# The second norm's road to the first expert pair: output halves in another order, scores in two bands, the normed x gathered before its weight and bias

## The chip, the cores and the metric

The kernel runs on one core of a Trainium2 chip. The metric is the device time of one execution in microseconds. The five engines of the core (TensorE for matmuls, VectorE, ScalarE, GpSimd, SyncE, which issues most DMAs) run their own instruction streams and wait for one another on semaphores.

## The reference, cut to what matters

One decoder layer, 256 tokens of width 1024, all in float32. The change lies between the end of cross attention and the mixture of experts:

```python
x = layer_norm(DN_ALPHA * x + memory_cross_attention(x, mem, w_cq[l], w_ckv[l], w_co[l]), ln2_g[l], ln2_b[l])
x = layer_norm(DN_ALPHA * x + moe_ffn(x, w_router[l], router_bias[l], w_exp_gu[l], w_exp_down[l],
                                      w_sh_gu[l], w_sh_down[l]), ln3_g[l], ln3_b[l])
# inside moe_ffn
scores = jax.nn.sigmoid(jnp.dot(t, w_router))          # 64 experts, 8 groups
choice = scores + router_bias
grp_score = jnp.sum(lax.top_k(grp, 2)[0], axis=-1)     # grp: choice by group
_, top_g = lax.top_k(grp_score, TOP_GROUPS)            # 4 groups of 8
_, idx = lax.top_k(jnp.where(emask, choice, -jnp.inf), TOP_K)   # 8 experts a token
gu = t @ w_sh_gu                                       # the shared expert
y = (jax.nn.silu(gu[:, :SHARED_FF]) * gu[:, SHARED_FF:]) @ w_sh_down
```

A layer norm is a subtraction of the mean and a division by the deviation, and then a weight and a bias for each of the 1024 columns. The kernel computes an expert only for the tokens that chose it.

## The kernel before

The tokens are two blocks of 128 (`t` = 0, 1). All products up to cross attention are made of weights that are cut in a rounded part and a rest (`w_hi`, `w_lo`), three matmuls for one. ScalarE rounds (line 668), VectorE makes the rest (line 966).

The cross attention's output product, `co`, is 8 outputs of 128 tokens by 256 columns in the order `t = k % 2`, column block `c = k // 2`, so the last but one output ends block 0 and the last one block 1. VectorE adds each to `xres` and takes statistics (lines 1210, 1212). After the fourth column block of a token block it has mean and variance (`variance`), ScalarE gives the root (line 826), and `normalise` (line 1221) leaves the normed x in `xres`, without weight and bias.

TensorE then turns (transposes) the 8 blocks of 128 columns of each token block (`turn`, line 1725) and fills the time to the next one with 13 matmuls whose result nobody reads (`keep_warm`, line 1570). ScalarE and VectorE leave the turned x in `x2T` with weight and bias (lines 866 and 1277). `x2T` feeds the router's scores (line 1773, 64 experts by 256 tokens), and the shared expert's product `sh` (4 outputs, line 1563). The scores go through a sigmoid, are turned back (line 1780), and VectorE chooses experts (lines 1290 to 1317) up to `sel`. TensorE counts `sel` (line 1790), VectorE makes from the counts the slots and the 0/1 matrices `onehot` (line 1343).

Meanwhile weight and bias are applied to `xres` itself, token block 0 on VectorE (lines 1236, 1237) and block 1 on GpSimd. The result is cut into `x2h` and `x2l` (lines 876 and 1285).

`gather` is four matmuls (lines 1805 to 1810): 128 columns of x, by `onehot`, give those columns of the tokens of 8 experts, 64 slots each. Eight of them make the input `xg` of the first 8 experts, in one of two buffers. ScalarE leaves the even ones from PSUM to SBUF (line 892), VectorE the odd ones (line 1372).

The expert loop has 32 pairs. A pair is `gate_up` (line 1856), `scatter` of the pair before (line 1845), `turn_onehot` (1866), one `gather` for the next 8 experts into bank `S[1]`, `turn_h` (1873), a second `gather` into `S[0]`, and `down` (1880). ScalarE's order in a pair is: silu of `h` (895), leave of the gather in `S[1]` (898), leave of the turned h, `hT` (901), which `down` waits for, and the two `yh` (907). The last four pairs have no gathers, since all 8 groups are then made. SyncE brings the experts' weights into 8 places of 2 MB, each in two halves of 1 MB (line 515), when `gate_up` or `down` has freed a place. Place 6 has its second half where `xres` lies. It was loaded once `x2l` was done (`split_l`).

Of the kernel before, what the change touches and what calls it, by code (L numbers as in the profile page):

```python
# [21 lines left out]
F32 = mybir.dt.float32  # L22
# [6 lines left out]
P = 128  # L29
SEQ = 256  # L30
# [53 lines left out]

OUT0, CHUNK0, DONE = {}, {}, []
for _k, _m, _c in STREAM:
    OUT0[_k], CHUNK0[_k] = sum(m for k, m, _ in STREAM[:len(OUT0)]), len(DONE)
    for _q in range(_m * _c):
        DONE.append(OUT0[_k] + (2 * (_q // 2) + 2 if _k in TOKEN_MAJOR else _q // _c + 1))
# [46 lines left out]
def layer_kernel(nc, small, rows, lnp, xT_in, memT_in, x_in, wdense, wstream, wshd, out):  # L136
    ctx = ExitStack()
    with ctx:
# [30 lines left out]
        neg_lam = tiny("neg_lam", [P, 1])  # L169
        lam_tmp = tiny("lam_tmp", [P, 64])  # L170
# [16 lines left out]
        dead_end = at  # L187
        bn = tiny("bn", [P, TB, 4, 6])
# [93 lines left out]
        wsd = sb("wsd", [P, 2, D], G)  # L282
        x2h = sb("x2h", [P, TB, D], Z, F32R)
        x2l = sb("x2l", [P, TB, D], Z + 8 * KIB, F32R)
# [57 lines left out]
        ln2_g, ln2_b = cs[:, C_LN2:C_LN2 + KB], cs[:, C_LN2 + KB:C_LN2 + 2 * KB]  # L342
# [135 lines left out]
        norm_pool = sem("norm_pool")  # L478
# [21 lines left out]
        def _(sp):  # L500
# [63 lines left out]
            sp.wait_ge(split_l, 2)  # L564
            expert_halves(6, 6)
# [29 lines left out]
            for t in range(TB):  # L595
                sp.wait_ge(ln_done, TB + 1 + t + 1)
# [5 lines left out]
        def _(pool):  # L602
# [37 lines left out]
            pool.wait_ge(xhat_done, 2)  # L640
            pool.wait_ge(ln_ld, 32)
            pool.wait_ge(xt_mm, 8)
            nc.gpsimd.tensor_tensor(xres[:, 1, :], xres[:, 1, :], ln2[:, 0, :], ALU.mult).then_inc(norm_pool, 1)
            pool.wait_ge(norm_pool, 1)
            nc.gpsimd.tensor_tensor(xres[:, 1, :], xres[:, 1, :], ln2[:, 1, :], ALU.add).then_inc(norm_pool, 1)
            pool.wait_ge(norm_pool, 2)
            pool.wait_ge(ln_done, TB + 1)
# [10 lines left out]
        def _(act):  # L658
# [164 lines left out]
            def norm_sqrt(which):  # L823
                for t in range(TB):
                    act.wait_ge(ln_var, TB * which + t + 1)
                    nc.scalar.activation(rstd[:, t:t + 1], rvar[:, t:t + 1], ACT.Sqrt).then_inc(ln_sqrt, 1)
# [8 lines left out]
            norm_sqrt(0)  # L835
# [25 lines left out]
            norm_sqrt(1)  # L861

            for t in range(TB):
                act.wait_ge(xt_mm, 4 + 2 * t + 1)
# [1188 lines left out]
```

## Time and profile before

| what | value |
|---|---|
| median of 3 runs | 1029.14 us (1027.52 to 1029.41) |
| the profiled execution | 1028.95 us |
| its span, first to last instruction | 1026.7 us |
| around the span | 2.25 us |
| TensorE busy | 997.2 us, 97% of the span |
| mean granted clock of TensorE | 0.993 |

Times in rows are microseconds from the start of the span. A busy TensorE says that instructions were in it, not that it ran at its peak. A row's bracket tells how long the engine was idle ahead of it and what ended that.

### The profile page before, as it was taken

What the parts mean: (1) busy time and instruction counts of PE and PEld (TensorE: products, weight loads), DVE (VectorE), ACT (ScalarE), POOL (GpSimd) and SP (SyncE); (2) the same over time, 40 slices, a digit from 0 to 9 for tenths busy, and PEclk for the clock granted to TensorE, in tenths of its full rate; (3) what the DMA queues carried; (4) which work ended last, traced back from release to release, by engine and by line L of the source; (5) the groups of instructions that cost most, each with busy time, mean ns of one, the idle gap of its engine ahead of it and who ended that gap; (6) DMA issues with size and microseconds to landing.
All of it is one profiled execution on the core that took longest, in us unless ns stands there. A gap on an engine that the chain in (4) does not pass through costs nothing.

```text
span 1026.7 us, 15465 instructions
## 1 busy us (share of the span) xinstructions
PE 997.2 (97%) x6376; PEld 714.2 (70%) x6377; DVE 524.5 (51%) x1049; ACT 375.8 (37%) x687; POOL 57.2 (6%) x53
## 2 busy tenths in 40 slices
PE   8999999999998999999999999999999999999994
PEld 7999999999998999998974444444444444444432
DVE  5999455767588966765686222322222222222223
ACT  5655535656576734345331111211121111111112
POOL 0001102333200000000020000000000000000000
PEclk9999999999999999999999999999999999999998
DMA  8564534333343545557837999999999999999972
GB/s 303 204 221 154 202 107 145 127 132 130 130 180 123 194 176 199 212 205 321 344 140 277 420 420 420 420 420 420 421 418 420 420 419 421 420 420 420 420 305 82
DMA packets 41654, 290.86 MB, mean 283 GB/s; under 512 B 4712, under 2 KB 5872, under 8 KB 6896
## 3 DMA queue, kind: packets, MB, share of 16 engines
q1 hardware_dynamic: 40800, 284.62, 69.7%
q0 software_dynamic: 784, 5.24, 1.3%
q8 instruction: 52, 0.85, 0.3%
q14 instruction: 18, 0.15, 0.0%
HBM read 288.78 MB, written 1.06 MB: 282 GB/s over the span
## 4 chain that ended last, share of the span: by engine, by line
PE 85%; DVE 9%; ACT 2%; issue 2%; DMA 1%; SPq 0%; ACTq 0%; DVEq 0%
PE stream L1538 22%; PE stream L1856 21%; PE stream L1880 11%; PE stream L1563 9%; PE work L1845 6%; DVE w_lo L966 3%; DVE acc L1003 3%; PE stream L1805 2%; DMA raw<-in_wdense 1%; PE stream L1806 1%; PE stream L1808 1%; PE stream L1810 1%; PE work L1664 1%; PE work L1640 1%; PE work L1831 1%
## 5 line engine op out<-in xcount | busy, mean ns | idle before, releaser
L966 DVE TENSOR_TENSOR w_lo<-raw,w_hi 128x1024 fp32r<-128x1024 f32 x142 | 171.5, 1227 | 61.4 <-ACT w_hi L668 61.3
L1856 PE MATMUL stream<-ring,xg 128*64 128x512 f32 x640 | 197.0, 592 | 0.8 <-issue 0.8
L668 ACT ACTIVATE w_hi<-raw 128x1024 fp32r<-128x1024 f32 x142 | 147.1, 1052 | 53.3 <-DMA raw<-in_wdense 39.2
L1538 PE MATMUL stream<-xT_hi,w_hi 128*128 128x256 f32 x560 | 160.4, 286 | 1.3 <-DVE w_lo L966 1.3
L1538 PE MATMUL stream<-xT_lo,w_hi 128*128 128x256 f32 x560 | 157.9, 282 | 0.0
L1538 PE MATMUL stream<-xT_hi,w_lo 128*128 128x256 f32 x560 | 157.8, 282 | 0.0
L1856 PEld LDWEIGHTS stream<-ring,xg 128*64 128x64 f32 x640 | 63.0, 137 | 91.5 <-issue 90.3
L1538 PEld LDWEIGHTS stream<-xT_hi,w_hi 128*128 128x128 f32 x560 | 106.1, 189 | 6.1 <-issue 3.5
L1538 PEld LDWEIGHTS stream<-xT_hi,w_lo 128*128 128x128 f32 x560 | 105.9, 189 | 0.0
L1538 PEld LDWEIGHTS stream<-xT_lo,w_hi 128*128 128x128 f32 x560 | 105.6, 189 | 0.2 <-issue 0.2
L1415 DVE TENSOR_TENSOR hh<-h,stream 128x256 f32<-128x256 f32 x32 | 13.5, 421 | 172.3 <-ACT h L895 172.3
L1442 DVE SCALAR_TENSOR_TENSOR yl<-stream,slot_gate,yh 128x512 fp32r<-128x512 f32 x64 | 48.0, 751 | 91.6 <-ACT yh L907 91.6
L895 ACT ACTIVATE h<-stream 128x256 f32<-128x256 f32 x32 | 12.3, 383 | 199.6 <-PE stream L1856 199.6
L907 ACT ACTIVATE yh<-stream,slot_gate 128x512 fp32r<-128x512 f32 x64 | 44.0, 687 | 101.3 <-PE stream L1880 101.3
L1880 PE MATMUL stream<-ring,hT 128*64 128x512 f32 x320 | 73.1, 598 | 1.3 <-DVE scatT L1422 1.3
L1856 PE MATMUL stream<-place_e,xg 128*64 128x512 f32 x128 | 56.2, 592 | 0.0
L1845 PE MATMUL work<-yh,scatT 128*128 128x512 f32 x128 | 53.8, 420 | 1.6 <-DVE yl L1442 1.6
L1845 PE MATMUL work<-yl,scatT 128*128 128x512 f32 x128 | 50.4, 394 | 0.0
L1880 PEld LDWEIGHTS stream<-ring,hT 128*64 128x64 f32 x320 | 21.2, 136 | 40.5 <-issue 34.2
L1845 PEld LDWEIGHTS work<-yh,scatT 128*128 128x128 f32 x128 | 24.0, 187 | 31.8 <-issue 25.1
L898 ACT ACTIVATE xg<-stream 128x512 f32<-128x512 f32 x28 | 16.7, 598 | 78.9 <-PE stream L1810 78.9
L1003 DVE SCALAR_TENSOR_TENSOR acc<-xpad,cs,acc 128x256 f32<-128x256 f32 x72 | 34.9, 485 | 2.6
(384 smaller groups left out, 2055.0 us busy)
## 6 DMA issues: line engine op xcount, KB each, us to landing
ring<-in_wstream SPq DMA_DIRECT2D x120, 1024.0 KB, 13.9
raw<-in_wdense SPq DMA_DIRECT2D x73, 1024.0 KB, 4.8
place_e<-in_wstream SPq DMA_DIRECT2D x24, 1024.0 KB, 14.8
place_m<-in_wstream SPq DMA_DIRECT2D x12, 1024.0 KB, 12.6
place_c<-in_wstream SPq DMA_DIRECT2D x12, 1024.0 KB, 14.1
place_w<-in_wstream SPq DMA_DIRECT2D x12, 1024.0 KB, 13.8
place_x<-in_wstream SPq DMA_DIRECT2D x12, 1024.0 KB, 15.3
ln<-in_lnp POOLq DMA_DIRECT2D x3, 1024.0 KB, 7.0
```

The lines of the kernel that those rows point to most:

```text
L668: nc.scalar.activation(w_hi[:, q % ROUNDED, :], raw[:, q % 6, :], ACT.Copy).then_inc(w_rounded, 1)
L898: nc.scalar.activation(feature_block((pair // 4 + 1) % 2, 2 * (pair % 4)), S[1][:], ACT.Copy).then_inc(gath_act, 1)
L907: nc.scalar.activation(yh[:, c * 512:(c + 1) * 512], (S[3], S[1])[c][:], ACT.Copy, scale=slot_gate[:, 0:1]).then_inc(yh_done, 1)
L966: tt(w_lo[:, q % 6, :], raw[:, q % 6, :], w_hi[:, q % ROUNDED, :].bitcast(F32), ALU.subtract).then_inc(w_rest, 1)
L1003: ins = stt(acc[:, b % 2, :], xpad[:, b % 4, j:j + SEQ], conv_w[:, b, j:j + 1], acc[:, b % 2, :], ALU.mult, ALU.add)
L1442: stt(yl[:, c * 512:(c + 1) * 512], (S[3], S[1])[c][:], slot_gate[:, 0:1], yh[:, c * 512:(c + 1) * 512].bitcast(F32), ALU.mult, ALU.subtra ...
L1538: last = mm(S[n % 4][:, 0:SEQ], w[:, b, :], a[:, kb, :], start=(kb + j == 0), stop=(kb == chunks * KB - 1 and j == len(parts) - 1))
L1563: last = mm(S[n % 4][:, 0:SEQ], a[:, kb, rows], w[:, cols, :], start=(kb + j == 0), stop=(kb == KB - 1 and j == len(parts) - 1))
L1805: mm(by_expert, x2h[:, 0, w], onehot[:, buf, 0], start=True, stop=False, skip_group_check=True)
L1845: last = mm(W[2 * t + c][:], scatT[:, t * P:(t + 1) * P], y[:, c * 512:(c + 1) * 512], start=False, stop=False, skip_group_check=True)
L1856: last = mm(S[2][e * SLOTS:(e + 1) * SLOTS, :], feature_block(buf, kb)[:, col + e * SLOTS:col + (e + 1) * SLOTS], tiles[e][kb // 4][:, kb ...
L1880: last = mm((S[3], S[1])[c][e * SLOTS:(e + 1) * SLOTS, :], hT[:, kb, e * SLOTS:(e + 1) * SLOTS], tile[e][:, o:o + 512], start=(kb == 0), s ...
```

## The change

- The order of the `co` outputs is a table: block 0's last two column blocks come ahead of block 1's. `chunk_here` now waits for each half of a weight tile by itself.
- Block 0 is normed ahead of `co`'s seventh output on VectorE and turned inside the eighth on TensorE, block 1 is turned inside the first `sh` output. `keep_warm` is not called here any more.
- The scores are made for each token block by itself, with the first four column blocks of x in PSUM partitions 0 to 63 and the last four in 64 to 127 (two bands). The turning back is a matmul with two stacked identities that adds the bands, and the sigmoid comes after it. The choice of experts has fewer VectorE steps.
- `xn_hi` and `xn_lo` are cut from the normed x without weight and bias, and these are gathered. Weight and bias are applied where a gathered block is left from PSUM: each of the 4 + 28 leaves on ScalarE and the same number on VectorE takes them from `gain2`, a copy of the norm's 2 x 8 columns, as a scale and a bias for each partition.
- Weight and bias of `xres` are applied later, all four operations on VectorE ahead of pair 0. The residual is added from `xres` in four steps where it was eight. The list of extra items is made in pair 1.
- The second half of place 6 is loaded after the residual has been added, in pair 0. The shared expert's down weights go to another buffer and are asked for after the last `sh` output.

```diff
+ORDER = {"co": [(0, 0), (1, 0), (0, 1), (1, 1), (0, 2), (0, 3), (1, 2), (1, 3)],
+         "sh": [(0, 0), (0, 1), (1, 0), (1, 1)]}
...
-            sp.wait_ge(split_l, 2)
-            expert_halves(6, 6)
+            expert_half(6, 6, 0)
             sp.wait_ge(proj_ready, DONE[-1])
             expert_halves(7, 7)
...
+                if pair == 0:
+                    sp.wait_ge(residual_done, 4)
+                    expert_half(6, 6, 1)
...
+            def leave_gathered(buf, kb, bank):
+                nc.scalar.activation(feature_block(buf, kb), bank[:], ACT.Identity, scale=gain2[:, kb:kb + 1],
+                                     bias=gain2[:, KB + kb:KB + kb + 1]).then_inc(gath_act, 1)
...
                 if pair < LAST_GROUP:
                     act.wait_ge(gath_mm, KB + 2 * pair + 1)
-                    nc.scalar.activation(feature_block((pair // 4 + 1) % 2, 2 * (pair % 4)), S[1][:], ACT.Copy
-                                         ).then_inc(gath_act, 1)
+                    leave_gathered((pair // 4 + 1) % 2, 2 * (pair % 4), S[1])
                 act.wait_ge(hT_mm, pair + 1)
...
+                link(nc.vector.tensor_copy(gain2[:], cs[:, C_LN2:C_LN2 + 2 * KB]))
...
+            add_output("co", {6: lambda: normalise(1, 0).then_inc(xhat_done, 1), 7: lambda: leave_x2T(0)})
+            normalise(1, 1).then_inc(xhat_done, 1)
+            leave_x2T(1)
...
+            rest_of_x(0)
...
-            link(ts(gmask[:], goff[:], TOP_GROUPS - 0.5, None, ALU.is_lt))
-            link(ts(goff[:], gmask[:], -MASKED, MASKED, ALU.mult, ALU.add))
-            for t in range(TB):
-                by_group = masked[:, t].rearrange("p (g e) -> p g e", g=EGROUPS)
-                link(tt(by_group, choice[:, t].rearrange("p (g e) -> p g e", g=EGROUPS),
-                        gmask[:, t].unsqueeze(2).to_broadcast([P, EGROUPS, 8]), ALU.mult))
-                link(tt(by_group, by_group, goff[:, t].unsqueeze(2).to_broadcast([P, EGROUPS, 8]), ALU.add))
+            link(ts(gmask[:], goff[:], TOP_GROUPS - 0.5, 0.5, ALU.is_lt, ALU.subtract))
+            link(stt(masked[:].rearrange("p t (g e) -> p t g e", g=EGROUPS),
+                     gmask[:].unsqueeze(3).to_broadcast([P, TB, EGROUPS, 8]), -4.0 * MASKED,
+                     choice[:].rearrange("p t (g e) -> p t g e", g=EGROUPS), ALU.mult, ALU.min))
...
+            for t in range(TB):
+                gain_bias(t)
...
-                            link(stt(bank, x2h[:, t, cols].bitcast(F32), ALPHA, bank, ALU.mult, ALU.add))
-                            stt(bank, x2l[:, t, cols].bitcast(F32), ALPHA, bank, ALU.mult, ALU.add
-                                ).then_inc(residual_done, 1)
+                            stt(bank, xres[:, t, cols], ALPHA, bank, ALU.mult, ALU.add).then_inc(residual_done, 1)
...
+                if pair == 1:
+                    list_items()
...
-            for t in range(TB):
-                pe.wait_ge(xhat_done, t + 1)
-                turn(t)
-                keep_warm(S[0][:, 0:SEQ], ocT_r[0][:, 0, 0:P], ocT_r[0][:, 1, :], 13)
...
+            def scores_of(t):
+                pe.wait_ge(x2T_act, 4 * t + 4)
+                pe.wait_ge(x2T_dve, 4 * t + 4)
+                for step in range(4):
+                    for band in range(2):
+                        kb = 4 * band + step
+                        last = mm(W[0][band * EXPERTS:(band + 1) * EXPERTS, t * P:(t + 1) * P], w_router[:, kb, :],
+                                  x2T[:, kb, t * P:(t + 1) * P], start=(step == 0), stop=(step == 3))
+                last.then_inc(router_mm, 1)
...
+            for k in range(8):
+                token_major("co", k, ocT_r, ready=(cav_rest, 2) if k == 0 else None,
+                            midway={1: lambda: turn_normed(0)} if k == 7 else {})
+            scores_of(0)
+            token_major("sh", 0, x2T, midway={6: lambda: turn_normed(1)})
+            token_major("sh", 1, x2T, midway={3: lambda: scores_of(1), 6: turn_scores})
             token_major("sh", 2, x2T)
...
+            token_major("sh", 3, x2T, midway={2: count_selected})
```

The order in which instructions stand on TensorE from the end of `co` to the first gather, before (`work` and `stream` are PSUM banks, `raw` the weights of `sh`, `cs` holds the identity and the router's weights; a row here is one product, which the trace shows as two instructions):

```order
L1725 MATMUL work<-cs,xres 128x128 x8
L1570 MATMUL stream<-ocT_hi 128x256 x13
L1725 MATMUL work<-cs,xres 128x128 x8
L1570 MATMUL stream<-ocT_hi 128x256 x13
L1773 MATMUL work<-x2T,cs 64x256 x8
L1563 MATMUL stream<-raw,x2T 128x256 x4
L1780 MATMUL work<-cs,scoresT 128x64 x2
L1563 MATMUL stream<-raw,x2T 128x256 x20
L1790 MATMUL work<-sel,cs 128x64 x4
L1563 MATMUL stream<-raw,x2T 128x256 x8
L1797 MATMUL work<-cs,hh 128x128 x2
```

And now, from the last matmuls of `co` (the first turning stands further up, inside the last `co` output):

```order
L1588 MATMUL stream<-w_lo,ocT_hi 128x256
L1797 MATMUL work<-x2T,cs 64x128 x8
L1588 MATMUL stream<-raw,x2T 128x256 x6
L1750 MATMUL work<-cs,xres 128x128 x8
L1588 MATMUL stream<-raw,x2T 128x256 x5
L1797 MATMUL work<-x2T,cs 64x128 x8
L1588 MATMUL stream<-raw,x2T 128x256 x3
L1804 MATMUL work<-two_ident,scoresT 128x64 x2
L1588 MATMUL stream<-raw,x2T 128x256 x12
L1811 MATMUL work<-sel,cs 128x64 x4
L1588 MATMUL stream<-raw,x2T 128x256 x6
L1826 MATMUL work<-cs,hh 128x128 x2
```

The 26 unread matmuls are gone, the scores are 16 products of 128 columns where they were 8 of 256, and the count of `sel` stands inside the last `sh` output instead of ahead of it.

ScalarE in the first two pairs of the expert loop, before:

```order
L895 ACTIVATE h_193<-stream 128x256
L898 ACTIVATE xg_0_176<-stream 128x512
L901 ACTIVATE hT<-stream 128x256
L907 ACTIVATE yh<-stream,slot_gate 128x512 x2
L895 ACTIVATE h_193<-stream 128x256
L898 ACTIVATE xg_0_176<-stream 128x512
```

And now:

```order
L915 ACTIVATE h_195<-stream 128x256
L905 ACTIVATE xg_0_178<-stream,gain_84 128x512
L920 ACTIVATE hT<-stream 128x256
L926 ACTIVATE yh<-stream,slot_gate 128x512 x2
L915 ACTIVATE h_195<-stream 128x256
L905 ACTIVATE xg_0_178<-stream,gain_84 128x512
```

Nothing moved here, but the leave of the gathered block, which stands ahead of the leave of `hT`, has `gain2` as a further input.

## Rows read from the trace of the kernel before

**Rows 1.** The page, part 1: busy us (share of span) xinstructions of each engine.

```profile
PE 997.2 (97%) x6376; PEld 714.2 (70%) x6377; DVE 524.5 (51%) x1049; ACT 375.8 (37%) x687; POOL 57.2 (6%) x53
```

**Rows 2.** Busy time by stretch: from:to, us, busy (xcount) each, PEclk, DMA share, GB/s.

```profile
508.70:534.00 25.30, 24.27 (x133) 20.11 (x133) 23.17 (x74) 8.43 (x15) 6.17 (x3) 1.00 0.34 127
...
534.00:542.20 8.20, 6.88 (x36) 5.90 (x37) 3.60 (x7) 3.70 (x8) 0.00 (x0) 1.00 0.97 373
...
562.00:949.00 387.00, 387.00 (x1804) 176.07 (x1801) 102.99 (x252) 69.41 (x132) 0.00 (x0) 1.00 1.01 418
```

**Rows 3.** The chain that ended last, in order of time: start us, us, what.

```profile
486.27 22.42 PE stream L1563 x192
...
562.06 6.87 PE stream L1856 x32
...
956.33 6.87 PE stream L1856 x32
...
983.62 6.87 PE stream L1856 x32
...
997.27 6.87 PE stream L1856 x32
```

**Rows 4.** TensorE in order of time, 508 to 543 us: start us, us, instructions [idle before <-releaser].

```profile
508.76 1.07 PE L1725 MATMUL work<-cs,xres 128*128 128x128 f32 x8
509.59 1.80 PE L1570 MATMUL stream<-ocT_hi 128*128 128x256 f32 x13
...
514.12 3.64 PE L1773 MATMUL work<-x2T,cs 128*64 128x256 f32 x16
...
519.88 8.90 PE L1563 MATMUL stream<-raw,x2T 128*128 128x256 f32 x40
...
528.61 1.00 PE L1790 MATMUL work<-sel,cs 128*128 128x64 f32 x8
529.45 3.67 PE L1563 MATMUL stream<-raw,x2T 128*128 128x256 f32 x16
...
534.00 0.41 PE L1797 MATMUL work<-cs,hh 128*128 128x128 f32 x2 [0.87 <-DVE hh L1366]
...
542.23 7.09 PE L1856 MATMUL stream<-ring,xg 128*64 128x512 f32 x32 [0.83 <-issue]
```

**Rows 5.** VectorE in order of time, 507 to 532 us.

```profile
507.81 0.81 DVE L1221 TENSOR_SCALAR xres<-xres,mv,rstd 128x1024 f32<-128x1024 f32 x1 [0.27 <-ACT rstd L826]
...
519.98 0.29 DVE L1290 COPY scores<-work 128x128 f32<-128x128 f32 x1 [0.50 <-PE work L1780]
...
526.41 0.23 DVE L1317 TENSOR_SCALAR sel<-choice 128x128 f32<-128x128 f32 x1
...
531.07 1.03 DVE L1343 TENSOR_TENSOR onehot<-cs,slot_of 128x384 fp32r<-128x384 f32 x2
```

**Rows 6.** ScalarE in order of time, one pair of the expert loop.

```profile
645.00 0.60 ACT L898 ACTIVATE xg<-stream 128x512 f32<-128x512 f32 x1 [2.63 <-PE stream L1810]
645.49 0.38 ACT L901 ACTIVATE hT<-stream 128x256 f32<-128x256 f32 x1
```

**Rows 7.** Who waited for whom: us in total, times, longest us.

```profile
PEld stream L1880 <- ACT hT L901: 7.0, 28, 0.3
```

**Rows 8.** Groups by line and shape, ScalarE: out<-in xcount | busy us, mean ns.

```profile
L898 ACT ACTIVATE xg<-stream 128x512 f32<-128x512 f32 x28 | 16.7, 598 | 78.9 <-PE stream L1810 78.9
...
L907 ACT ACTIVATE yh<-stream,slot_gate 128x512 fp32r<-128x512 f32 x64 | 44.0, 687 | 101.3 <-PE stream L1880 101.3
...
L866 ACT ACTIVATE x2T<-work,cs 128x128 f32<-128x128 f32 x8 | 3.0, 455 | 0.2 <-PE work L1725 0.2
```

**Rows 9.** Groups by line and shape, VectorE.

```profile
L1237 DVE TENSOR_TENSOR xres<-xres,ln 128x1024 f32<-128x1024 f32 x1 | 3.3, 3252 | 0.0
...
L1277 DVE TENSOR_SCALAR x2T<-work,cs 128x128 f32<-128x128 f32 x8 | 2.6, 403 | 0.0
...
L1285 DVE TENSOR_TENSOR x2l<-xres,x2h 128x1024 fp32r<-128x1024 f32 x2 | 2.4, 1221 | 0.0
```

**Rows 10.** DMA issues of the expert weights (line 515), time to landing.

```profile
DMA to landing us min/median/max: 4.8/14.0/22.8
```

More of the change, by code:

```diff
@@ L83, with block_of, last_output @@
 OUT_KIND = [k for k, m, _ in STREAM for _ in range(m)]
+ORDER = {"co": [(0, 0), (1, 0), (0, 1), (1, 1), (0, 2), (0, 3), (1, 2), (1, 3)],
+         "sh": [(0, 0), (0, 1), (1, 0), (1, 1)]}
+def block_of(kind, k):
+    return ORDER[kind][k] if kind in ORDER else (k % TB, k // TB)
+def last_output(kind, m, pair):
+    return max(k for k in range(m) if block_of(kind, k)[1] == pair)
 OUT0, CHUNK0, DONE = {}, {}, []
@@ L187, in layer_kernel @@
         dead_end = at
+        gain2 = tiny("gain2", [P, 2 * KB])
         bn = tiny("bn", [P, TB, 4, 6])
@@ L1318, in _, with shared_product @@
             ve.wait_ge(sel_done, 1)
-            link(tt(gates_e[:], scores[:], sel[:], ALU.mult))
-            link(nc.vector.tensor_reduce(w_sum[:], gates_e[:], AX.X, ALU.add))
-            link(nc.vector.reciprocal(w_rcp[:], w_sum[:]))
-            for t in range(TB):
-                link(ts(gates_e[:, t, :], gates_e[:, t, :], w_rcp[:, t:t + 1], ROUTED_SCALE, ALU.mult, ALU.mult))
-            rest_of_x(0)
-            for t in range(TB):
-                zeros = ones[:, 0:SLOTS - WINDOW].unsqueeze(1).to_broadcast([P, 2 * PER_GROUP, SLOTS - WINDOW])
-                tt(onehot[:, :, t, :, unused[t]], zeros, zeros, ALU.subtract)
-            ve.wait_ge(router_mm, 3)
+            rest_of_x(1)
+            def shared_product(t):
+                n = out_index("sh", 2 * t + 1)
+                ve.wait_ge(sh_silu, t + 1)
+                ve.wait_ge(proj_ready, n + 1)
+                if t:
+                    ve.wait_ge(hsT_mm, t)
+                tt(hh[:], h1[:], S[n % 4][:, 0:FF], ALU.mult).then_inc(sh_done, 1)
+            shared_product(0)
+            ve.wait_ge(router_mm, 4)
             in_block = [W[2][:, t * EXPERTS:(t + 1) * EXPERTS] for t in range(TB)]
@@ L1348, in _ @@
             make_onehot(0, slice(0, PER_GROUP))
-            rest_of_x(1)
+            shared_product(1)
+            link(tt(gates_e[:], scores[:], sel[:], ALU.mult))
+            link(nc.vector.tensor_reduce(w_sum[:], gates_e[:], AX.X, ALU.add))
+            link(nc.vector.reciprocal(w_rcp[:], w_sum[:]))
+            for t in range(TB):
+                link(ts(gates_e[:, t, :], gates_e[:, t, :], w_rcp[:, t:t + 1], ROUTED_SCALE, ALU.mult, ALU.mult))
             def make_gates(pair):
@@ L1458, in _ @@
                     ve.wait_ge(o_gath, i + 1)
-                    for c in range(2):
-                        nc.vector.tensor_copy(xg[1][c][:, :, 0:P],
-                                              S[c][:].rearrange("p (k s) -> p k s", k=4)).then_inc(o_xg, 1)
+                    for k in range(KB):
+                        leave_gathered(xg[1][k // 4][:, k % 4, 0:P], k, S[k // 4][:, (k % 4) * P:(k % 4 + 1) * P]
+                                       ).then_inc(o_xg, 1)
                     ve.wait_ge(o_h1, i + 1)
@@ L1815, in _ @@
             for kb in range(KB):
[L1816 to L1818 removed]
+                if kb in (0, 2):
+                    turn_shared(kb // 2)
                 elif kb >= 4:
@@ L1930, in _ @@
                     for k in range(KB):
-                        parts = [(x, t) for t in range(TB) for x in (x2h, x2l)]
+                        parts = [(x, t) for t in range(TB) for x in (xn_hi, xn_lo)]
                         for n, (x, t) in enumerate(parts):
```

218 lines of the change are left out of this document (97 added, 121 removed).

## The prediction

> **What bounds the kernel now.** I read the page's engine totals first: TensorE is busy for 97% of the span, the next engine for half of it [rows 1]. So the question is what TensorE does and waits for in the two places that the change touches. The windows tell them apart [rows 2]. From the end of `co` at 508.7 us to the first gather at 534.0 us TensorE is busy for 24.3 of 25.3 us; in the gathers, to 542.2 us, for 6.9 of 8.2 us; in the expert loop for all of 387 us, at the full clock (granted 1.00, the 2.4 GHz level). DMA is as full as TensorE there (share 1.01), so it has to be asked whether weights or matmuls set the loop's pace. The chain of the span answers: it goes through TensorE alone, and a pair with gathers takes (956.33 - 562.06) / 27 = 14.60 us, one without 997.27 - 983.62 = 13.65 us [rows 3]. Weights land 4.8 to 22.8 us after their issue [rows 10], and a place is needed again some two and a half pairs, 35 us, after it is freed, so they are 12 us or more early. The loop is TensorE's, and what delays TensorE by a tenth in each pair counts 28 times.
>
> One such wait is already there: 28 times the weight load of `down` sits 0.25 us idle until ScalarE has left `hT` [rows 7]. In a pair ScalarE leaves the gathered block first (0.60 us), and `hT` begins 0.49 us after it began, when it is nearly done [rows 6]. So `hT` is late because ScalarE is still at the leave ahead of it.
>
> **The stretch to the first gather.** TensorE before: 508.7 to 534.0 us, 25.3 us [rows 2, 4]. After, from the same 508.7 us:
> - Turning block 0 stands inside `co`'s last output: 509.59 - 508.76 = 0.83 us [rows 4], and `co` ends at 509.5. It waits for block 0's norm. A `co` output takes 22.42 / 8 = 2.80 us [rows 3], so block 0's last one ends at 503.1 where it ended at 505.9; the normalise that began at 507.81 [rows 5] begins at about 505.0 and is over at 505.9, when the last output begins. No wait.
> - Scores: 16 instructions of 256 columns took 517.7 - 514.1 = 3.6 us [rows 4]. Now 32 of 128 columns, two bands at a time. `gate_up` works in two bands too: 32 instructions of 512 columns in 6.87 us [rows 3], half of what the score row would make of them. So 1.8 us for both blocks; no gain, 3.6 us, if bands don't overlap.
> - `sh`: 40 instructions in 8.73 us (528.61 - 519.88), so 64 in 14.0 us. Unchanged.
> - Second turning 0.83 us, turning of scores 0.4 us (four instructions at the turnings' 0.1), count of `sel` 529.45 - 528.61 = 0.84 us.
>
> Sum 0.83 + 1.8 + 14.0 + 0.83 + 0.4 + 0.84 = 18.7 us; the 26 unread matmuls (3.6 us, 2 x (511.4 - 509.6) [rows 4]) have gone. That would be 527.4 us. Now the waits. The turned scores are there when TensorE has done `co`, both score parts, the second turning and 1 3/4 `sh` outputs: 518.7 us, and at VectorE after the sigmoid (its table is loaded while TensorE works) at 519.3 us. From there VectorE took 526.64 - 519.98 = 6.66 us to `sel` [rows 5]; six short instructions at 0.22 us go (a copy, half of a product, one of the masks' offsets, three of four mask steps), so 5.3 us: `sel` at 524.7 us. TensorE is at the count at 523.9 us and waits 0.8 us; `sh` ends at 528.1 us. VectorE then does `xn_lo` of block 1 (1.22 us [rows 9]), the shared product (0.4), five short ones for the slots (1.2) and the one-hots (1.03 [rows 5]): 528.5 us. The first gather begins at 528.5 us, 5.5 us earlier than 534.0.
>
> The gathers take 8.2 us to the first `gate_up` [rows 4]. One of the waits in them, 0.5 us for the second shared product, goes, since block 1's is now ready when its turn comes. VectorE's last leave gets two per-partition operands: 403 ns for 128x128 with them [rows 9] against 290 ns for the copy of the same size [rows 5], so 0.1 us. Pair 0 starts 5.5 + 0.5 - 0.1 = **5.9 us earlier**.
>
> **The loop.** ScalarE's leave of the gather now takes scale and bias from `gain2`. The trace has no such instruction at 128x512. Its neighbours: a plain leave 598 ns, one with a scale operand 687 ns (+89), and one with both at 128x128, 455 ns [rows 8]. A plain one of 128x128 would be 270 ns, by the 0.22 us between 128x512 and 128x256 [rows 6], so both cost 185 ns there, and twice 89 is 178 ns. I take 0.18 us. Bounds: 0.09 us (one operand's price) and 0.25 us. `hT` begins that much later, `down` waits for it, nothing lies between: 28 x 0.18 = **5.0 us later** (2.5 to 7.0). The Trainium skill, "ScalarE: Activation LUTs", section "What ACT_TABLE_LOAD costs", gives about 93 ns for each such pointer operand; by it the loss would be 28 x 0.186 = 5.2 us, and it is the rule that speaks against this change. The one-operand row, 89 ns, agrees with it.
>
> **The rest.** Costed at nothing in the loop: the four weight-and-bias operations that come ahead of pair 0 on VectorE. At 1.22 us each (the row without GpSimd beside it) they take 4.9 us, less than the list of items that leaves that place for pair 1, and there it lies under `gate_up` of pair 2. If they took 3.25 us each, as the one beside GpSimd's did [rows 9], `h` of pair 0 would be 1 to 2 us late once. The Trainium skill, "SBUF — State Buffer", section "Who interferes with whom", says that VectorE and GpSimd block each other only when both use the shared port; GpSimd has no arithmetic there now, so by it the short price holds. Also at nothing: place 6's second half, issued some 20 us after pair 0 starts, 17 us before pair 2 needs it, against 5 us to land on an idle queue. It puts 1 MB more into the full stream behind it, 2.5 us of the 12 in hand. The down weights of the shared expert land under `gate_up` of pair 0. The copy to `gain2` stands in the opening stretch, where the weights' rests are made on VectorE: 0.2 us, like the shortest rows here.
>
> Sum against the profiled execution: 1028.95 - 5.9 + 5.0 + 0.2 = **1028.3 us**. That execution is 0.02% under the median of the runs, so this is no change to 0.1% below. About 0.2% is what a measurement of this kernel can tell from no change.
>
> **The rivals.**
> - *The loop pays nothing or half.* If the leave costs no more at this size, or `hT` slips in ahead, the time is 1028.95 - 5.9 + 0.2 = 1023.3 us; at one operand's price 1025.8 us. For it: no row of that size with both operands. Against: rows 8 price one of them at that size, and rows 6 and 7 show no slack.
> - *The gain in front is half.* Bands that don't overlap (+1.8 us), or VectorE's chain from scores to one-hots later than summed, which the gathers wait for: 1030 to 1031 us, mostly still no change.
> - *Slower: the leave costs more than 0.29 us a pair.* From 28 x 0.29 = 8.1 us on the loss passes the gain by 2.3 us. If the price of both operands grew with the columns (185 ns at 128), it could be 0.35 us and more: 1028.95 - 5.9 + 0.2 + 9.8 = 1033.1 us. Against: the one-operand price at 512 columns is 89 ns. The other road to slower, weights that come too late since the loop starts earlier, needs the 12 us in hand to vanish; their issues move with the loop, so they don't.
>
> **How the numbers follow.** The forecast 0.6. Loop pays half or less 0.2. Gain in front half 0.1, of which 0.02 slower. Leave dearer than 0.29 us 0.1. Faster by over 0.2% (below 1027.1 us): the second case and a little of the first, 0.24. Slower (over 1031.2 us) 0.13. Within: 0.63. The range goes from 1025.4 us (the loop at one operand's price, a little more in front) to 1031.0 us (half the gain in front, full loss).
>
> **What would show it.** Right: pair 0's first `gate_up` at about 536.3 us; TensorE's wait for `sel` of 0.8 us inside the last `sh` output; a ScalarE leave of 780 ns; a wait for `hT` of 0.43 us where it was 0.25, and a pair of 14.78 us where it was 14.60, with 13.65 us unchanged in the last four. Wrong: a pair still at 14.60 us (faster), a clock row below 1.00 between 509 and 536 us, waits of `gate_up` on weights, or a late first turning inside `co`.

## The result and the profile after

| what | before | after |
|---|---|---|
| median of 8 runs each, one chip | 1028.89 us (1027.49 to 1029.41) | 1024.34 us (1023.10 to 1026.15) |
| ratio | | 0.9963, 95% interval 0.9954 to 0.9972 |
| profiled execution, its span | 1028.95, 1026.7 us | 1023.10, 1021.1 us |
| mean granted clock in it | 0.993 | 0.996 |

The change makes the kernel 0.37% faster, some 4.5 us. The forecast was 1028.3 us, and the low end of its range was 1025.4 us, so the measured median lies outside. The prediction held it likeliest that no change could be told, and the interval is clear of that. TensorE is the bound as before. The question is which of the two terms, 5.9 us won in front and 5.0 us lost in the loop, was off.

The page, part 1, and the windows (from:to, us, busy (xcount) of TensorE, weight load, VectorE, ScalarE, GpSimd, PEclk, DMA share, GB/s), which answer to [rows 1, 2]:

```profile
PE 991.6 (97%) x6368; PEld 708.1 (69%) x6369; DVE 524.2 (51%) x1043; ACT 382.7 (37%) x688; POOL 51.6 (5%) x51
```

```profile
503.53:525.97 22.44, 22.08 (x147) 18.97 (x144) 15.65 (x61) 8.74 (x17) 0.00 (x0) 1.00 0.50 188
525.97:533.58 7.61, 6.66 (x36) 5.99 (x37) 5.49 (x14) 4.19 (x7) 0.53 (x1) 1.00 0.86 324
553.52:945.00 391.48, 390.69 (x1812) 177.49 (x1808) 108.37 (x273) 74.22 (x132) 1.05 (x2) 1.00 1.01 418
```

The first window opens with the turning of block 0 and closes where the gathers begin: TensorE idles for 0.36 us in it. The chain of the span, which answers to [rows 3], tells the rest. The time from its first row to its first `gate_up` of 32 matmuls is the front, the time from there to the last one is the loop.

```profile
483.52 20.01 PE stream L1588 x171
503.53 0.87 PE work L1750 x8
504.41 2.46 PE stream L1588 x21
506.86 1.02 PE work L1797 x16
...
513.71 1.02 PE work L1797 x16
...
516.23 0.41 PE work L1804 x4
...
533.58 7.09 PE stream L1884 x32
...
553.52 6.87 PE stream L1884 x32
...
568.23 6.87 PE stream L1884 x32
...
991.62 6.87 PE stream L1884 x32
```

- **Front.** 533.58 - 483.52 = 50.06 us, where it was 542.23 - 486.27 = 55.96 us: 5.90 us less, where 5.9 was forecast. That the last digit fits is luck: five further executions with this same front (those of the experiments on the loop and the clock) took 50.16 to 50.30 us, and three more of the old front 55.95 or 55.96, so the gain is 5.7 to 5.9 us.
- **Loop.** 991.62 - 533.58 = 458.04 us, where it was 997.27 - 542.23 = 455.04 us [rows 3, 4]: 3.00 us more, not 5.0. A pair with gathers takes 568.23 - 553.52 = 14.71 us, 0.11 more than 14.60.
- **Behind the loop** nothing moved: 29.4 and 29.5 us to the end of the span.
- **Ahead of `co`.** The first row stands at 483.52 us where it stood at 486.27. Little of the change lies there: the copy to `gain2`, one short VectorE operation for the stacked identities, and the waiting by halves, which the earlier products of this kind share. These 2.75 us are a part of the 5.6 us by which the spans differ, and they need a cause of their own.

### The profile page after: what moved, and what is told of

It is laid out like the page before. It is cut to its first block, busy times and chain, and to the rows that moved or that the text cites. A ratio compares the mean times of both kernels' runs of the same rounds, so it can differ in the third digit from the quotient of the medians.

```text
span 1021.1 us, 15439 instructions
## 1 busy us (share of the span) xinstructions
PE 991.6 (97%) x6368; PEld 708.1 (69%) x6369; DVE 524.2 (51%) x1043; ACT 382.7 (37%) x688; POOL 51.6 (5%) x51
## 4 chain that ended last, share of the span: by engine, by line
PE 87%; DVE 7%; ACT 3%; DMA 2%; issue 1%; SPq 0%; ACTq 0%; DVEq 0%
PE stream L1563 24%; PE stream L1884 22%; PE stream L1908 11%; PE stream L1588 9%; PE work L1873 6%; DVE w_lo L985 2%; DVE acc L1023 2%; PE stream L1834 2%; DMA raw<-in_wdense 2%; PE stream L1835 1%; PE stream L1837 1%; PE stream L1839 1%; PE work L1689 1%; ACT w_hi L678 1%; PE work L1665 1%
## 5 line engine op out<-in xcount | busy, mean ns | idle before, releaser
L905 ACT ACTIVATE xg<-stream,gain 128x512 f32<-128x512 f32 x32 | 25.0, 780 | 81.2 <-PE stream L1839 81.1
L1382 DVE TENSOR_SCALAR xg<-stream,gain 128x512 f32<-128x512 f32 x32 | 25.9, 810 | 24.9 <-PE stream L1839 24.9
## 6 DMA issues: line engine op xcount, KB each, us to landing
ring<-in_wstream SPq DMA_DIRECT2D x120, 1024.0 KB, 14.8
```

The lines of the kernel that those rows point to most:

```text
L905: nc.scalar.activation(feature_block(buf, kb), bank[:], ACT.Identity, scale=gain2[:, kb:kb + 1], bias=gain2[:, KB + kb:KB + kb + 1]).then_ ...
L1382: return ts(dst, src, gain2[:, kb:kb + 1], gain2[:, KB + kb:KB + kb + 1], ALU.mult, ALU.add)
```

## Where the front's gain shows

TensorE in order of time, which answers to [rows 4]:

```profile
522.22 1.10 PE L1811 MATMUL work<-sel,cs 128*128 128x64 f32 x8 [0.36 <-DVE sel L1330]
523.16 2.81 PE L1588 MATMUL stream<-raw,x2T 128*128 128x256 f32 x12
525.91 0.44 PE L1826 MATMUL work<-cs,hh 128*128 128x128 f32 x2
...
527.70 0.38 PE L1826 MATMUL work<-cs,hh 128*128 128x128 f32 x2
...
533.58 0.65 PE L1884 MATMUL stream<-ring,xg 128*64 128x512 f32 x2 [0.95 <-ACT xg L905]
```

ScalarE's last leave ahead of the loop:

```profile
531.92 0.78 ACT L905 ACTIVATE xg<-stream,gain 128x512 f32<-128x512 f32 x1 [0.74 <-PE stream L1839]
```

VectorE in order of time, which answers to [rows 5]:

```profile
502.32 0.81 DVE L1241 TENSOR_SCALAR xres<-xres,mv,rstd 128x1024 f32<-128x1024 f32 x1 [0.27 <-ACT rstd L835]
...
516.96 0.29 DVE L1309 TENSOR_TENSOR choice<-scores,row 128x128 f32<-128x128 f32 x1 [2.20 <-ACT scores L886]
...
521.93 0.23 DVE L1330 TENSOR_SCALAR sel<-choice 128x128 f32<-128x128 f32 x1
...
524.83 1.03 DVE L1357 TENSOR_TENSOR onehot<-cs,slot_of 128x384 fp32r<-128x384 f32 x2
...
532.67 0.81 DVE L1382 TENSOR_SCALAR xg<-stream,gain 128x512 f32<-128x512 f32 x1 [0.69 <-PE stream L1839]
```

Each row has its counterpart in the prediction. Block 0 is normed 18.80 us behind the first `co` instruction where it was 21.54, one output sooner. The choice takes 522.16 - 516.96 = 5.2 us (5.3 forecast). TensorE waits for `sel` as forecast, but 0.36 us and not 0.8: its own score parts took 1.02 us each where 0.9 was summed, and the 52 matmuls of the shared product ahead of the wait took 11.8 us where 11.4 was, so it comes later to the same wait. The stretch of the gathers begins 42.4 us behind the first `co` instruction (forecast: 5.5 us sooner than the 47.7 of before; measured 5.3). From there to the first `gate_up` it is 7.67 us where it was 8.23, so 0.2 us that are missing ahead of the gathers come back in them. The second turning of the shared product (527.70) has no bracket: the 0.5 us wait there has gone. The row at 533.58 names ScalarE's `xg`, but that leave ended at 531.92 + 0.78 = 532.70; VectorE's last one ended at 532.67 + 0.81 = 533.48, just ahead. A wait for two semaphores is read with both senders' rows beside it. It was VectorE's leave, as the prediction had it.

## Where the loop's loss shows

ScalarE in one pair, which answers to [rows 6]; then the wait for `hT`, which answers to [rows 7] (us in total, times, longest); then the groups by shape, which answer to [rows 8, 9].

```profile
563.48 0.78 ACT L905 ACTIVATE xg<-stream,gain 128x512 f32<-128x512 f32 x1 [2.65 <-PE stream L1839]
564.15 0.38 ACT L920 ACTIVATE hT<-stream 128x256 f32<-128x256 f32 x1
```

```profile
PEld stream L1908 <- ACT hT L920: 9.8, 28, 0.4
```

```profile
L905 ACT ACTIVATE xg<-stream,gain 128x512 f32<-128x512 f32 x32 | 25.0, 780 | 81.2 <-PE stream L1839 81.1
```

```profile
L1410 DVE TENSOR_TENSOR xres<-xres,ln 128x1024 f32<-128x1024 f32 x2 | 2.5, 1225 | 0.1
...
L1382 DVE TENSOR_SCALAR xg<-stream,gain 128x512 f32<-128x512 f32 x2 | 1.6, 810 | 1.5 <-PE stream L1839 1.5
```

The leave costs 780 ns, as forecast: 182 ns more than the plain one's 598. The Trainium skill, "ScalarE: Activation LUTs", section "What ACT_TABLE_LOAD costs", says about 93 ns for each operand that is a column of per-partition values; 598, 687 and 780 ns (none, one, two) agree. `hT` starts 0.67 us behind the leave's start where it was 0.49, so 0.18 us later, as forecast too. But the wait grew only from 0.25 to 9.8 / 28 = 0.35 us, and the pair by 0.11. So some 0.07 us of the 0.18 went into something that was there before. Where it went is seen in the two kernels' last gather matmul, `down`'s first weight load and matmul. Before, and after:

```profile
645.75 0.33 PE L1810 MATMUL stream<-onehot,x2l 128*128 128x384 f32 x1
...
646.01 0.13 PEld L1880 LDWEIGHTS stream<-place_m,hT 128*64 128x64 f32 x1 [0.25 <-ACT hT L901]
```

```profile
564.22 0.34 PE L1839 MATMUL stream<-onehot,xn_lo 128*128 128x384 f32 x1
...
564.58 0.20 PEld L1908 LDWEIGHTS stream<-ring,hT 128*64 128x64 f32 x4 [0.34 <-ACT hT L920]
```

Before, `hT` ended at 645.49 + 0.38 = 645.87 us and `down` loaded 0.14 us later; after, it ended at 564.53 and `down` loaded 0.05 us later. The bracket in the second row blames `hT` for 0.25 us, though `hT` had been there for the last 0.14 us of it. That is a hint, and the experiments below settle it.

The four operations on `xres` took 1.22 to 1.23 us each, with no work of GpSimd beside them, so the short price was right. The Trainium skill, "SBUF — State Buffer", section "Who interferes with whom", says that the two engines hold each other up only where both use the shared port; the row agrees. Weights land in about the same time, which answers to [rows 10]:

```profile
DMA to landing us min/median/max: 5.1/14.9/22.2
```

## The 2.75 us ahead of `co`

TensorE in order of time, before, and then after, at the two places where it waits between 320 and 440 us (the turning of attention's output and of the normed x):

```profile
325.32 0.70 PE L1712 MATMUL work<-z,cs 128*128 128x256 f32 x2 [0.96 <-DVE z L1126]
...
434.44 1.06 PE L1725 MATMUL work<-cs,xres 128*128 128x128 f32 x8 [2.36 <-DVE xres L1227]
```

```profile
325.29 0.70 PE L1737 MATMUL work<-z,cs 128*128 128x256 f32 x2 [0.95 <-DVE z L1146]
...
433.03 1.07 PE L1750 MATMUL work<-cs,xres 128*128 128x128 f32 x8 [2.34 <-DVE xres L1247]
```

Up to 325 us the executions are level, and their waits are the same. By the next place they are 1.41 us apart, and by `co` 2.75. The windows of the same stretches say why, first three and one shorter of before, then two of after; the column before the last two is the granted clock:

```profile
326.00:332.00 6.00, 6.00 (x41) 6.00 (x39) 3.67 (x3) 0.86 (x2) 0.00 (x0) 0.72 0.00 0
432.00:434.00 2.00, 0.08 (x1) 0.00 (x0) 0.99 (x1) 0.89 (x2) 0.00 (x0) 1.00 0.73 307
434.00:438.00 4.00, 3.56 (x21) 3.59 (x22) 3.86 (x9) 1.45 (x4) 0.00 (x0) 0.68 0.00 0
```

```profile
327.00:328.00 1.00, 1.00 (x7) 1.00 (x6) 1.00 (x2) 0.00 (x0) 0.00 (x0) 0.50 0.00 0
```

```profile
326.00:332.00 6.00, 6.00 (x53) 6.00 (x53) 3.65 (x3) 1.18 (x4) 0.00 (x0) 1.00 0.00 0
...
434.00:438.00 4.00, 4.00 (x36) 4.00 (x36) 3.93 (x7) 2.50 (x6) 0.00 (x0) 1.00 0.05 6
```

Behind each of the two waits TensorE ran for a while at its lower level, 1.2 GHz (granted 0.50 in the window at 327 us), in the profiled execution of before, and not in that of after. It did 41 matmuls in 6 us instead of 53. Each of the two falls cost about 1.4 us. Other executions of the same programs have them or not: the runs of after with a mean clock of 0.996 took 1023.1 to 1023.4 us, those at 0.994 took 1024.1 to 1024.5, those at 0.992 took 1025.9 to 1026.15. The median of before lies at two falls, that of after near one.

That these 2.75 us are the clock's and not the change's is seen where the falls are equal: kernels made from the changed one whose profiled execution had both falls (swap, one band, unread matmuls put back) reach `co` at 486.15 to 486.46 us, beside 486.27 in before. Runs of equal mean clock also differ by the same amount at either end: at 0.996 one of before took 1026.24 us and two of after 1023.10 and 1023.42; at 0.992 those of before took 1028.98 to 1029.78 and two of after 1025.92 and 1026.15.

So the profiles add up: -5.90 (front) + 3.00 (loop) - 2.75 (ahead of `co`) = -5.65 us from the start of the span to the last `gate_up`, 997.27 to 991.62. The `gain2` copy costs 0.14 us at the end of the convolutions (89.89 us instead of 89.75). At 325 us some 0.1 of it is left: the changed kernel's executions stand at 325.29 to 325.43 us there, those of the old one without the copy at 325.19 to 325.32.

## The experiments on the loop

The table has the time of each kernel, the time from the first to the last `gate_up` (L), a pair with gathers, and the mean clock. Neither L nor the pair holds a fall of the clock in any of them, so one execution tells what a tenth of a microsecond in each pair makes. Over all kernels with an undelayed loop L lies between 454.90 and 455.54 us, with the dearer leave ahead of `hT` between 457.98 and 458.04.

| kernel | time, us | L, us | pair, us | clock |
|---|---|---|---|---|
| before | 1028.95 | 455.04 | 14.60 | 0.993 |
| after | 1023.10 | 458.04 | 14.71 | 0.996 |
| after, `hT` ahead (swap) | 1023.04 | 454.90 | 14.60 | 0.992 |
| after, one operand | 1022.01 | 455.35 | 14.61 | 0.994 |
| before with two operands | 1031.00 | 457.98 | 14.71 | 0.994 |
| before, `hT` ahead | 1028.73 | 455.20 | 14.61 | 0.992 |

**`hT` ahead of the gathered block, in the changed kernel.**

```diff
+                act.wait_ge(hT_mm, pair + 1)
+                nc.scalar.activation(hT[:], S[2][:, 0:2 * P].rearrange("p (k s) -> p k s", k=2), ACT.Copy
+                                     ).then_inc(hT_cp, 1)
                 if pair < LAST_GROUP:
                     act.wait_ge(gath_mm, KB + 2 * pair + 1)
                     leave_gathered((pair // 4 + 1) % 2, 2 * (pair % 4), S[1])
-                act.wait_ge(hT_mm, pair + 1)
-                nc.scalar.activation(hT[:], S[2][:, 0:2 * P].rearrange("p (k s) -> p k s", k=2), ACT.Copy
-                                     ).then_inc(hT_cp, 1)
```

> The changed kernel with one exchange in ScalarE's loop: hT is left ahead of the gathered block, so that the dearer leave delays nobody. Slack theory (of the 0.27 us between the starts of the last gather matmul and of down's first one, all but the late part is TensorE's own, and before the change hT had some 0.07 us to spare): a pair with gathers takes 14.60 us instead of 14.71, the span is 28 x 0.11 = 3.1 us shorter. Wait theory, as predicted blind (the 0.1 us in which TensorE stood idle before down was a wait for hT): the pair falls below the 14.60 us of before, to 14.50. Other-part theory (something else in the changed kernel shortens the pair by 0.07 us): 14.53 us.

Measured: the pair went to 14.60 us and no lower. Had there been a wait for `hT` in before, it would have gone to 14.50. ScalarE and the weight load in one pair of it:

```profile
639.64 0.39 ACT L917 ACTIVATE hT<-stream 128x256 f32<-128x256 f32 x1 [2.85 <-PE stream L1901]
```

```profile
640.43 0.13 PEld L1908 LDWEIGHTS stream<-place_m,hT 128*64 128x64 f32 x1 [0.24 <-issue]
```

`hT` is there at 640.03 us, 0.40 us ahead, and the weight load still sits idle for 0.24 us; now no releaser is named. From the last gather's matmul (640.17) to `down`'s first it is 0.26 us, before 0.27. This time is TensorE's own. `down` is in another form of array (128*64) than the gather (128*128), and a gather's matmul has a pitch of 0.18 us, so some 0.08 us would be lost at the switch. The Trainium skill, "TensorEngine Tiling (Array Packing)", section "Key Properties", says that a change of the tiling mode drains TensorE first; the rows fit that, but no run here took the switch away.

**One operand instead of two.** The leave in the loop has the scale alone; the bias is left out of these 28 blocks.

```diff
-                    leave_gathered((pair // 4 + 1) % 2, 2 * (pair % 4), S[1])
+                    nc.scalar.activation(feature_block((pair // 4 + 1) % 2, 2 * (pair % 4)), S[1][:], ACT.Copy,
+                                         scale=gain2[:, 2 * (pair % 4):2 * (pair % 4) + 1]
+                                         ).then_inc(gath_act, 1)
```

> The changed kernel with only the scale operand on ScalarE's leave in the loop (its bias is left out there, so the output isn't the reference's). The leave should take 687 ns. Slack theory: hT is 0.09 us later than in the kernel before, of which 0.07 to 0.08 is absorbed: the pair takes 14.61 to 14.62 us. Wait theory: 14.60 + 0.09 = 14.69 us, or half of the measured excess, 14.65 to 14.66.

Measured: the leave took 689 ns, 91 more than the plain one, and the pair 14.61 us. The first operand costs a pair next to nothing, the second 0.10 us. A price in proportion is excluded (it would be 14.65 us); a slack of some 0.08 us is what fits.

**Two operands in the kernel before.** These blocks get weight and bias twice here.

```diff
-                    nc.scalar.activation(feature_block((pair // 4 + 1) % 2, 2 * (pair % 4)), S[1][:], ACT.Copy
-                                         ).then_inc(gath_act, 1)
+                    nc.scalar.activation(feature_block((pair // 4 + 1) % 2, 2 * (pair % 4)), S[1][:], ACT.Identity,
+                                         scale=gain2[:, 2 * (pair % 4):2 * (pair % 4) + 1],
+                                         bias=gain2[:, KB + 2 * (pair % 4):KB + 2 * (pair % 4) + 1]).then_inc(gath_act, 1)
...
+                link(nc.vector.tensor_copy(gain2[:], cs[:, C_LN2:C_LN2 + 2 * KB]))
```

> The kernel before with nothing changed but ScalarE's leave in the loop, which takes scale and bias operands (weight and bias are applied twice to these blocks, so the output isn't the reference's), and the copy that holds them. Slack theory: the pair takes 14.71 us, the loop 3.0 us longer, the stretch ahead of it as before. Other-part theory: 14.78 us, 5.0 us longer. The copy in the opening stretch costs 0.15 us at the end of the convolutions (89.9 instead of 89.75 us).

Measured: L grew by 2.94 us and the pair to 14.71. That is the loss of the loop to 0.06 us: this one edit makes it, and no other part of the change is needed for it.

**`hT` ahead, in the kernel before.** The edit is that of the first experiment, with before's plain leave.

> The kernel before with hT left ahead of the gathered block. Slack theory: the pair stays at 14.60 us within 0.02, since hT was never late. Wait theory: 14.50 us, 2.8 us less in the loop.

Measured: the pair stays at 14.61 us, L at 455.20. The wait that rows 7 show for before is worth nothing.

## The experiments on the front

The measure is the time from the first `co` instruction to the first `gate_up` (F), 55.96 us before and 50.06 after (up to 50.30 in other executions, so each cost below holds to some 0.2 us). Three parts of the change are taken back, each by itself. The order of `co`'s outputs, the shorter choice of experts and the steps that moved on VectorE are not; their part is read from rows alone.

**Scores in one band.**

```diff
...
-                for step in range(4):
-                    for band in range(2):
-                        kb = 4 * band + step
-                        last = mm(W[0][band * EXPERTS:(band + 1) * EXPERTS, t * P:(t + 1) * P], w_router[:, kb, :],
-                                  x2T[:, kb, t * P:(t + 1) * P], start=(step == 0), stop=(step == 3))
+                for kb in range(KB):
+                    last = mm(W[0][0:EXPERTS, t * P:(t + 1) * P], w_router[:, kb, :],
+                              x2T[:, kb, t * P:(t + 1) * P], start=(kb == 0), stop=(kb == KB - 1))
...
```

What is cut leaves and turns back the scores from the one band alone.

> The changed kernel with the scores in one band: 16 instructions of 128 columns one behind the other for each token block, instead of two bands of 8 beside each other. Everything else as in the changed kernel, in which the time from the first co instruction to the first gate_up is 50.06 us and each score part takes 1.02 us. Bands overlap (theory): a part takes about 1.8 us (16 of 256 columns took 3.64), both stand ahead of the turned scores on which VectorE's choice starts, so the time to the first gate_up is 51.7 us (51.5 to 51.9). Rival, the score parts are hidden under VectorE's leaves of x2T or the matmuls aren't what bounds them: 50.1 us. Pair stays 14.71 us. Whole 1025 us give or take the clock's falls at 325 and 434 us, about 1.5 us each.

The chain of it:

```profile
509.91 1.89 PE work L1795 x16
...
521.00 0.60 PE work L1802 x4
```

Measured: F is 538.55 - 486.46 = 52.09 us, 2.03 more, a little over what was expected. The two score parts give 2 x (1.89 - 1.02) = 1.74 of it, the turning of the scores from half the partitions 0.60 - 0.41 = 0.19, a longer `co` 0.11. Bands overlap: a part takes 1.02 us with its 16 instructions in two bands, and 1.89 with all in one.

**The unread matmuls put back**, 26 in one piece.

```diff
                             midway={1: lambda: turn_normed(0)} if k == 7 else {})
+            keep_warm(W[3][:, 0:SEQ], ocT_r[0][:, 0, 0:P], ocT_r[0][:, 1, :], 26)
             scores_of(0)
```

> The changed kernel with the 26 unread matmuls put back, in one piece ahead of the first score part. Theory: TensorE alone sets the stretch from co to VectorE's choice, so removing them gave their full 3.6 us, and first co instruction to first gate_up is 50.06 + 26 x 0.117 = 53.1 us by the pace of co's matmuls there, 53.7 us by the rows of before (13 in 1.80 us). Rival: the new order moved waits for the norm and for the leaves of x2T to where they would be without these matmuls, so that they would fill waits again: under 52 us. Pair 14.71 us, whole 1026 to 1028 us by the clock's falls at 325 and 434 us.

Measured: F is 539.62 - 486.15 = 53.47 us. The matmuls themselves take 3.11 us in the chain, which is also their share in F; the other 0.3 us lies in `co`, ahead of them: its sixth output began 0.1 us late, and the turning inside the eighth came at 20.3 us instead of 20.0. Executions without these matmuls vary there by up to 0.2 us too. So nothing hid the unread matmuls, and to drop them gave their full time, 3.1 us.

**Both halves of a weight tile at once.**

```diff
+                if t == 0:
+                    chunk_here(q)
+                    chunk_here(q + 1)
                 for kb in range(KB):
                     if kb in midway:
                         midway[kb]()
-                    if t == 0 and kb % 4 == 0:
-                        chunk_here(q + kb // 4)
```

> The changed kernel, but each output waits for both halves of its weight tile at its start, as in the kernel before. In the changed kernel the sixth co output begins at 497.5 us and VectorE ends the rest of the second half of its weights at 498.3 us. Theory: the sixth output would wait 0.8 us, since in the new order (block 0 first) this column block comes two outputs sooner, so first co instruction to first gate_up is 50.9 us, and waiting by halves is a part of the gain of the front that my prediction had at nothing. Rival: VectorE or ScalarE, not TensorE, set the rest's time and so the norm's; then no more than 0.2 us, 50.1 to 50.3. Pair 14.71 us, whole 1024 to 1026 us.

TensorE in order of time:

```profile
499.95 0.35 PE L1589 MATMUL stream<-w_hi,ocT_hi 128*128 128x256 f32 x1 [1.26 <-DVE w_lo L985]
```

Measured: F is 536.17 - 484.69 = 51.48 us, 1.42 more: the sixth output waits 1.26 us. The chain goes back from that wait through both rests (2.37 us) and a rounding (1.07 us) to a DMA of the raw weights of 6.00 us. In the changed kernel VectorE ends the same rests at 498.32 us, 14.8 us behind the first `co` instruction, here 15.1; the time of these rests varies by some tenths from one execution to the next, which is why 0.8 us was too little. The prediction had this part of the change at nothing. With block 0's columns drawn forward, their weights come only just in time, and without the waiting by halves the new order would lose 1.2 to 1.4 us of its gain.

## The experiments on the clock

**Waits filled.** Unread matmuls in TensorE's waits at 322, 325 and 432 us, in the kernel before, in the changed one, and in the changed one with `hT` ahead.

```diff
...
             for g in range(GROUPS):
+                if g >= 2:
+                    bank_free(out_index("cv", 0))
+                    keep_warm(S[out_index("cv", 0) % 4][:, 0:SEQ], memT_r[0][:, 0, 0:P], memT_r[0][:, 1, :],
+                              (0, 0, 14, 6)[g])
...
+            keep_warm(W[3][:, 0:SEQ], memT_r[0][:, 0, 0:P], memT_r[0][:, 1, :], 19)
```

> The kernel before with unread matmuls (14, 6 and 19 of 256 columns) in TensorE's waits at 322, 325 and 432 us, after which the granted clock fell to 0.5 for 3.4 us in some executions. Clock theory (each such fall costs about 1.5 us, and falls come at random in either kernel): no fall before the last 12 us, and 1025.9 us, 3.0 less than the two-fall executions of before. Rival (the clock has no part; the change's gain beyond front and loop lies elsewhere): 1028.9 us, or more where the unread matmuls are in the way.

> The changed kernel with the same unread matmuls. Clock theory: 1023.0 us, the execution without falls, and 2.9 us less than the filled kernel before: the 5.9 us in front less 3.0 us in the loop. Rival: 1024.3 us, 4.5 less than the filled kernel before.

> The changed kernel with the unread matmuls and with hT left ahead of the gathered block: both costs out. 1020.0 us by the clock theory and the slack theory together; 1021.3 us if the clock has no part.

> The changed kernel with hT left ahead of the gathered block, timed. 3.0 us less than the changed kernel: 1021.3 us in the median, in steps of some 1.5 us by the number of falls of the clock (1020.1, 1021.4, 1023.0).

| kernel | median, us | runs | ratio to before, 95% |
|---|---|---|---|
| before | 1029.06 (1026.24 to 1029.78) | 15 | |
| before, filled | 1026.58 (1026.17 to 1027.04) | 11 | 0.9980 (0.9971 to 0.9989) |
| after, filled | 1023.40 (1023.04 to 1024.08) | 5 | 0.9949 (0.9936 to 0.9963) |
| after, filled, `hT` ahead | 1020.63 (1020.36 to 1020.71) | 5 | 0.9920 (0.9907 to 0.9934) |
| after, `hT` ahead | 1021.92 (1020.12 to 1023.47) | 5 | 0.9933 (0.9919 to 0.9946) |

The window of the filled kernel before, with no fall in it:

```profile
326.00:332.00 6.00, 6.00 (x54) 6.00 (x53) 3.55 (x3) 1.24 (x4) 0.00 (x0) 1.00 0.00 0
```

With TensorE busy in those waits the clock stayed at its upper level there in the profiled executions of all three. The medians fell and the spread shrank (3.5 us in before, 0.9 filled). All three came out 0.4 to 0.7 us above what was expected, and 0.3 to 0.5 above the fastest run of the same kernel with its waits open (1026.24, 1023.10, 1020.12 us); so the unread matmuls cost a little themselves, and where is not known. Between the two filled kernels the change is worth 1026.58 - 1023.40 = **3.2 us**; by the profiles it is 5.90 - 3.00 = 2.90 us, less 0.1 for the copy. The 4.55 us between the medians of the first comparison hold some 1.4 us more, about one fall. Whether the change itself has to do with that is open, but little speaks for it. Its waits at these places are as long as before, and three other kernels made from the changed one had both falls in their profiled execution, as said above.

`hT` ahead gives 1023.40 - 1020.63 = 2.8 us, the loss of the loop (3.0 us by the profiles). This last kernel is the fastest of all, 8.4 us under before.

## Why the prediction was wrong, step by step

- **Front, -5.9 us: right in mechanism and in sum, with small misses that cancel.** The norm came one output sooner, the turning in `co` had no wait, bands overlap, VectorE took its 5.3 us to `sel`, the unread matmuls had been hidden by nothing, and the wait for the second shared product is gone. Off were the score parts (1.02 for 0.9 us each), the wait for `sel` (0.36 for 0.8 us) and the unread matmuls (3.1 us, where 3.6 was read from rows 4; the sum does not use it). The gathers began 5.3 us sooner and not 5.5, and took 0.6 us less and not 0.4.
- **Weights by halves: costed at nothing, without a reason.** The waiting by halves is worth 1.2 to 1.4 us in the new order. The prediction asked whether the norm was in time for the eighth output, and not whether the weights were in time for the sixth. The sum held because the change has this part: that is luck, not working.
- **`gain2`, +0.2 us: a little high** (0.14 where it stands, some 0.1 further on). **The four operations on VectorE at 1.22 us each, the late half of place 6, the weights in hand: right**, since the loop is longer by the dearer leave alone.
- **The loop, +5.0 us: this step failed; it is 3.0 us** (2.4 to 3.1 over all executions). The leave's price (0.18 us) and `hT`'s delay (0.18 us) were right. What failed is "`down` waits for it, nothing lies between", and "rows 6 and 7 show no slack". Row 7's 0.25 us were read as TensorE waiting for `hT`. They were TensorE's own time between two kinds of matmul, and `hT` came some 0.08 us early. The row 645.49 + 0.38 = 645.87 us stood in rows 6, and `down`'s first matmul began at 646.02 us: the slack could have been read from the trace of before. Of the signs that it named, the leave of 780 ns came true; the wait of 0.43 us (0.35) and the pair of 14.78 us (14.71) did not. With 3.0 us in its place the sum would have been 1026.3 us, faster by 0.25%, inside the range.
- **The execution that the sum was made against: this base failed too.** It had two falls of the clock, 2.75 us together. The prediction read the clock in the stretches of the change (1.00) and not where the mean of 0.993 came from, and took them over into the forecast as fixed. The two runs of the changed kernel with both falls, 1025.92 and 1026.15 us, lie inside the range and beside 1026.3; the six with fewer took the median below it. With the loop's term alone put right the forecast would still have been 2 us too high.
- **The rivals.** "The loop pays nothing or half" (0.2) was the nearest in size: half was right, by a reason it did not name: a slack, and neither a cheaper operand nor an `hT` that slips in ahead. The rival of half the gain in front and the one of a leave dearer than 0.29 us a pair did not come: the front gave its full 5.9 us, and the leave cost 0.18 more.

## What to carry to other kernels

A wait row tells how long an engine was idle and who signalled last, not how much sooner it could have started. Before a delay is multiplied by a loop's count, look at the end of the awaited instruction and the start of the waiting one in one iteration, and at what the gap is where no one has to be waited for. And where a mean clock is under 1.00, find the stretches that make it so before an execution serves as the base of a sum: here they were behind short waits of TensorE in a part where the change does next to nothing.

## What the runs showed of the hardware

- The granted clock fell to its lower level behind waits of TensorE of 1.75 and 0.96 us (at 322 and 325 us) and of 2.36 us (at 432), in some executions and not in others of one program. A fall cost about 1.4 us. One execution (before, `hT` ahead) had a single fall, but a longer one, from 324 to 331 us, which cost 2.4 us; its mean clock, 0.992, is that of two. 39 unread matmuls in the waits took the falls away: 1029.06 to 1026.58 us.
- A weight load of the form 128*64 behind matmuls of the form 128*128 began 0.26 us behind the last matmul's start even where its data had been there for 0.40 us; that matmul's pitch is 0.18 us.
- On VectorE, too, a leave of 128x512 took longer as an operation with two per-partition operands: 810 ns, where the plain copy in the kernel before took 692. No run here parts the operands' price from that of the operation.
- The 16 instructions of a score part took 1.02 us in two bands of the array and 1.89 us in one.
